# One decoder layer with 32 routed experts: refill order in three stages, norm 2, choice and last scatter reordered

## What was changed

SyncE: the refill order has three stages in place of two. Up to expert 5 it is as before; for experts 6 to 9 the shared refill is one expert ahead but behind the down refill; from expert 10 on it is in front of it. Two loads ahead of the loop change places. Norm 2: the second token tile is scaled first, the gains and low parts follow in another order, the query projection starts after two low parts in place of three, and one piece of the value projection stands where 26 idle transposes were. The copy of h into PSUM for tile 0 (`place_rows(0)`) moves behind the router, in place of 16 idle transposes; `ntop` is computed behind the choice. ScalarE loads the root's table behind the last gate, and the last scatter is written out in both branches.

```diff
@@ -469,11 +469,11 @@
                 sp.dma_start(bias_f[rows, 2 * D:3 * D], b2[0]).then_inc(bias_loaded, 16)
             sp.wait_ge(piece_used, len(PIECES))
             load_down(0, 0, 1)
-            sp.wait_ge(h_placed, 2)
-            load_extra(1, 1)
             sp.wait_ge(xo_done, XH)
             sp.wait_ge(router_done, 1)
             load_down(1, 1, 1)
+            sp.wait_ge(h_placed, 2)
+            load_extra(1, 1)
             sp.wait_ge(ranked, 1)
             for t in range(TT):
                 sp.wait_ge(part_ready[t], 2)
@@ -502,7 +502,7 @@
                 sp.wait_ge(down_used, e * 4 + 4)
                 load_whole_down(e + 2, odd)
 
-            deep = NE // 2
+            deep, near = 6, 10
             for n in range(2):
 
                 sp.wait_ge(up_used, n + 1)
@@ -529,12 +529,19 @@
                     refill_down(pair * 2 + odd, odd)
 
             refill_shared(deep, 0)
-            with sp.Fori(0, (NE - 4 - deep) // 2) as pair:
+            with sp.Fori(0, (near - deep) // 2) as pair:
                 for odd in range(2):
                     refill_first_units(pair * 2 + (deep + odd), odd)
                     refill_middle(pair * 2 + (deep + odd), odd)
+                    refill_down(pair * 2 + (deep + odd), odd)
                     refill_shared(pair * 2 + (deep + 1 + odd), 1 - odd)
-                    refill_down(pair * 2 + (deep + odd), odd)
+
+            with sp.Fori(0, (NE - 4 - near) // 2) as pair:
+                for odd in range(2):
+                    refill_first_units(pair * 2 + (near + odd), odd)
+                    refill_middle(pair * 2 + (near + odd), odd)
+                    refill_shared(pair * 2 + (near + 1 + odd), 1 - odd)
+                    refill_down(pair * 2 + (near + odd), odd)
 
 
             def refill_halves(e, odd):
@@ -810,10 +817,8 @@
             split_weights(AT[X_V1, 2], AT[X_Q0, 0])
             norm_stats(2, 1, h, in_rows(hn), residual_added(0))
             split_weights(AT[X_Q0, 0], AT[X_Q0, 2])
-            split_rows(2, pair_a, (0, 1))
-            split_weights(AT[X_Q0, 2], AT[X_Q0, 3])
-            split_rows(2, pair_a, (2, 3))
-            split_weights(AT[X_Q0, 3], AT[X_Q1, 0])
+            split_rows(2, pair_a, range(4))
+            split_weights(AT[X_Q0, 2], AT[X_Q1, 0])
             act.wait_ge(piece_used, done_count(X_V1))
             nc.scalar.activation(Vx[:, :, GW:2 * GW], banks(4, 6), ACT.Copy).then_inc(group_kept, 1)
             split_weights(AT[X_Q1, 0], AT[X_Q1, 3])
@@ -890,7 +895,7 @@
             act.wait_ge(table_ready, 2)
             for free in (actT_ready, sgT_ready):
                 act.sem_inc(free, 1)
-            def more_blocks(e):
+            def more_blocks(e, root_after=False):
                 count = act.value_load(tab[0:1, 0, bass.ds(e, 1)], min_val=0, max_val=T)
                 with act.If(count > SLOTS):
                     first = act.value_load(tab[0:1, 1, bass.ds(e, 1)], min_val=0, max_val=NE)
@@ -906,6 +911,8 @@
                                                  ACT.Copy).then_inc(m_actT, 1)
                             act.wait_ge(m_scattered, n)
                             act.sem_inc(m_closed, 1)
+                    if root_after:
+                        nc.scalar.activation(unused[:, :], eps[:, :], ACT.Sqrt)
 
             def gate(e):
                 act.wait_ge(glu_ready, e + 1)
@@ -930,11 +937,11 @@
             gate(NE - 2)
             keep_act(NE - 2)
             gate(NE - 1)
+            load_table(ACT.Sqrt, 6)
             keep_act(NE - 1, actT_last)
             keep_gated(NE - 2)
             keep_gated(NE - 1)
-            more_blocks(NE - 1)
-            load_table(ACT.Sqrt, 6)
+            more_blocks(NE - 1, root_after=True)
 
             for t in range(TT):
                 if t == 0:
@@ -1211,20 +1218,20 @@
                                 split_weights(AT[X_V1, 2], AT[X_V1, 2] + 1)
                 if norm == 2:
                     split_weights(AT[X_V1, 3], AT[X_V1, 3] + 1)
-                norm_gain(norm, 0)
-                norm_rows(norm, 1, h, hn)
-                if norm == 2:
-                    norm_gain(2, 1)
-                    split_weights(AT[X_Q0, 0], AT[X_Q0, 2])
+                    norm_rows(2, 1, h, hn)
+                    split_weights(AT[X_Q0, 0], AT[X_Q0, 1])
+                    for n in range(4):
+                        norm_gain(2, n)
+
                     rows_lo(pair_a, 0, 11)
+                    rows_lo(pair_a, 2, 13)
+                    split_weights(AT[X_Q0, 1], AT[X_Q0, 2])
                     rows_lo(pair_a, 1, 12)
-                    norm_gain(2, 2)
-                    norm_gain(2, 3)
-                    split_weights(AT[X_Q0, 2], AT[X_Q0, 3])
-                    rows_lo(pair_a, 2, 13)
                     rows_lo(pair_a, 3, 14)
-                    split_weights(AT[X_Q0, 3], AT[X_Q1, 0])
+                    split_weights(AT[X_Q0, 2], AT[X_Q1, 0])
                 else:
+                    norm_gain(norm, 0)
+                    norm_rows(norm, 1, h, hn)
                     for n in range(1, 4):
                         norm_gain(norm, n)
 
@@ -1298,7 +1305,6 @@
                     ins.then_inc(top_found, 1)
             link(ins)
             dve.wait_ge(top_found, 2)
-            nc.vector.tensor_scalar(ntop[:, :], top8[:, :, 0], -1.0, None, ALU.mult).then_inc(router_max, 1)
             link(nc.vector.tensor_copy(idx8f[:, :, :], idx8[:, :, :]))
             link(nc.vector.tensor_tensor(hits,
                                          iota_s[:, 0:NE].unsqueeze(1).unsqueeze(3).to_broadcast([P, TT, NE, TOPK]),
@@ -1307,6 +1313,7 @@
             with nc.allow_low_precision("a sum of at most one 1"):
                 nc.vector.tensor_reduce(sel[:, :, :], hits, axis=AX_X, op=ALU.add).then_inc(chosen, 1)
             dve.wait_ge(chosen, 1)
+            nc.vector.tensor_scalar(ntop[:, :], top8[:, :, 0], -1.0, None, ALU.mult).then_inc(router_max, 1)
 
             dve.wait_ge(ranked, 1)
             link(nc.vector.scalar_tensor_tensor(out=posm[:, :, 0:NE],
@@ -1535,7 +1542,7 @@
 
                 for p in range(4):
                     if split_before is not None and p in (0, 2):
-                        pe.wait_ge(pair_ready, split_before + (3 if p == 0 else 4))
+                        pe.wait_ge(pair_ready, split_before + (2 if p == 0 else 4))
                     feature_piece(g, p, bank, pair)
 
             pe.wait_ge(consts_ready, 2)
@@ -1663,15 +1670,9 @@
                         last.then_inc(rows_done, 1)
             token_piece(X_V1, 2, 4, pair_b)
             turn_rows(2, 0, hn)
-            token_piece(X_V1, 3, 4, pair_b)
             pe.wait_ge(residual_ready, 4)
             turn_rows(2, 1, hn)
-            for _ in range(26):
-
-                nc.tensor.transpose(ps[:, 2, 0:P], ident[:, :], ident[:, :])
-
-
-
+            token_piece(X_V1, 3, 4, pair_b)
             whole_group(X_Q0, 2, pair_a, split_before=10)
 
             def more_queries(p):
@@ -1774,8 +1775,6 @@
             pe.wait_ge(residual_ready, 8)
             place_rows(1)
             turn_rows(3, 1, hn)
-            pe.wait_ge(hnT_ready, 10)
-            place_rows(0)
             pe.wait_ge(hnT_ready, 12)
             pe.wait_ge(router_loaded, 32)
             pe.wait_ge(masks_ready, 9)
@@ -1793,9 +1792,7 @@
                 pe.sem_inc(free, 1)
             pe.wait_ge(loop_zeroed, 2)
 
-            for _ in range(16):
-
-                nc.tensor.transpose(ps[:, 4, 0:P], ident[:, :], ident[:, :])
+            place_rows(0)
             pe.wait_ge(chosen, 1)
             nc.tensor.matmul(ps[:, 7, P:P + NE], before_b[:, :], sel[:, 0, :], start=True, stop=True)
             nc.tensor.matmul(ps[:, 7, P + NE:P + 2 * NE], ones_b[:, :], sel[:, 0, :], start=True, stop=False)
@@ -2005,19 +2002,25 @@
             down_of_last(0, e, b_pick, actT, lambda: turn_act_of(e + 1))
             pe.wait_ge(actT_ready, e + 3)
             turn_gated(pickg_turned)
-            ahead = pe.mark_branch_hint_location()
             pe.wait_ge(y_ready, e + 2)
             down_of_last(2, e + 1, b_pick_last, actT_last, lambda: scatter_previous(e + 1))
             turn_gated(pickg_turned)
             count = pe.value_load(tab[0:1, 0, bass.ds(e + 1, 1)], min_val=0, max_val=T)
-            pe.br_cond(count <= SLOTS, "no_more_last", "more_last").branch_hint(ahead)
-            with nc.body("more_last", valid_engines=bass.OrderedEngineSet([pe.engine])):
+            def last_scatter():
+                pe.wait_ge(y_ready, NE + 1)
+                pe.wait_ge(sgT_ready, NE + 1)
+                scatter(sgT, y_sb, scattered, tile0_scattered)
+
+            pe.br_cond(count > SLOTS, "far_last", "usual_last")
+            with nc.body("usual_last", valid_engines=bass.OrderedEngineSet([pe.engine])):
+                last_scatter()
+                pe.br("all_scattered")
+            with nc.body("far_last", valid_engines=bass.OrderedEngineSet([pe.engine])):
```

(9 more changed lines are left out.)

## The computation

```python
h = x
hn = rmsnorm(h, ln_mix_g); proj = hn @ w_in            # 1024 x 3584
h = h + concat(moba_attention(...), hgrn2(...)) @ w_out
h = h + cross_attention(rmsnorm(h, ln_x_g), mem, ...)  # "norm 2": query, key, value, output
xn = rmsnorm(h, ln_moe_g)                              # "norm 3"
top_v, top_i = lax.top_k(xn @ w_router + b_router, 4)  # the choice
gates = softmax(top_v)
for e in range(32):      # rows of xn that chose e
    hcat = xn @ w1[e] + b1[e]                          # 1024 x 2048 f32, 8 MB
    act = glu * sigmoid(1.702 * glu) * (lin + 1)       # clamped at 7
    out += gate * (act @ w2[e] + b2[e])                # 1024 x 1024 f32, 4 MB
return rmsnorm(h + out, ln_f_g)
```

## The kernel as it stood

| | before |
|---|---|
| time, median of three | 1208.49 us |
| the profiled execution's own time / its span | 1208.2 us / 1206.4 us |
| TensorE busy | 1133.8 us (94%) |
| VectorE, ScalarE, GpSimd busy | 382.8, 255.7, 121.0 us |
| HBM read | 442.67 MB |
| chain of waits, by engine | TensorE 52%, DMA 40%, VectorE 6% |
| DMA wait of the expert loop in the chain, first and last | from 414.89 us, to 1193.56 us |
| ScalarE's last table load | from 1196.64 us, 1.28 us |
| last scatter (L1866) | from 1197.24 us |

### Its profile

How to read it: one execution, slowest core, us unless ns; L and a number is a source line. 1 busy time by engine, 2 the same in 40 slices (tenths; PEclk the granted TensorE clock), 3 DMA queues, 4 the chain that set the end, 5 groups by cost and what they waited for, 6 DMA issues and landing times.

```text
span 1206.4 us, 17783 instructions
## 1 busy us (share of the span) xinstructions
PE 1133.8 (94%) x7116; PEld 566.3 (47%) x7117; DVE 382.8 (32%) x771; ACT 255.7 (21%) x375; POOL 121.0 (10%) x98
## 2 busy tenths in 40 slices
PE   7999999998999999999999999999999989999986
PEld 7978887984334333333333333333343333333432
DVE  7987955436212111111112121111221221211112
ACT  7655344545201100000101010000110110100002
POOL 7442234432000000000000000000000000000000
PEclk9999999998999999999999999999999999999999
DMA  8643334978999999999999999989999999999996
GB/s 264 248 144 102 108 120 140 396 268 316 428 429 428 429 432 430 428 430 432 426 426 432 427 432 428 435 355 428 427 434 432 424 428 432 428 432 428 428 424 249
DMA packets 44780, 444.24 MB, mean 368 GB/s; under 512 B 5532, under 2 KB 5576, under 8 KB 24264
## 3 DMA queue, kind: packets, MB, share of 16 engines
q1 hardware_dynamic: 44744, 443.74, 88.9%
HBM read 442.67 MB, written 1.05 MB: 368 GB/s over the span
## 4 chain that ended last, share of the span: by engine, by line
PE 52%; DMA 40%; DVE 6%; ACT 1%; issue 1%; SPq 1%; POOLq 0%; DVEq 0%; ACTq 0%
DMA expert_ring<-in_w_dram 29%; PE ps L1834 23%; PE ps L1498 13%; DMA odd_up<-in_w_dram 10%; PE ps L1857 7%; PE ps L1866 2%; PE ps L1818 2%; PE ps L1592 1%; DVE w_lo L982 1%; PE ps L1712 1%; PE ps L1687 1%; DVE expert_ring L1095 1%; ACT front_ring L916 1%; PE ps L1842 1%; DVE odd_down L1134 0%
## 5 line engine op out<-in xcount | busy, mean ns | idle before, releaser
L1834 PE MATMUL ps<-expert_ring,front_ring 128*64 128x512 f32 x1264 | 290.0, 612 | 27.8 <-DMA expert_ring<-in_w_dram 26.8
L1834 PEld LDWEIGHTS ps<-expert_ring,front_ring 128*64 128x64 f32 x1264 | 90.7, 141 | 214.3 <-issue 171.5
L1418 DVE TENSOR_SCALAR front_ring<-ps 128x512 f32<-128x512 f32 x32 | 22.1, 692 | 412.8 <-PE ps L1760 412.8
L1834 PE MATMUL ps<-odd_up,front_ring 128*64 128x512 f32 x512 | 116.6, 609 | 7.3 <-DMA odd_up<-in_w_dram 7.0
L1857 PE MATMUL ps<-expert_ring,front_ring 128*64 128x512 f32 x528 | 117.4, 595 | 3.3 <-DMA expert_ring<-in_w_dram 1.7
L614 POOL TENSOR_TENSOR w_lo<-front_ring,w_hi 128x512 fp32r<-128x512 f32 x68 | 104.1, 1535 | 150.9 <-ACT w_hi L674 150.7
L912 ACT ACTIVATE front_ring<-front_ring 128x512 f32<-128x512 f32 x32 | 20.1, 629 | 451.3 <-DVE front_ring L1418 451.3
L1857 PE MATMUL ps<-odd_down,front_ring 128*64 128x512 f32 x496 | 110.1, 595 | 1.3 <-DMA odd_down<-in_w_dram 0.5
L641 POOL TENSOR_TENSOR odd_up<-front_ring,expert_ring 128x512 f32<-128x512 f32 x1 | 1.3, 1264 | 916.1 <-ACT front_ring L950 916.1
L674 ACT ACTIVATE w_hi<-front_ring 128x1024 fp32r<-128x1024 f32 x68 | 71.2, 1055 | 45.6 <-PE ps L1498 43.9
L1435 DVE CAST front_ring<-bias_rows 128x64 bf16 (+1 forms) x31 | 6.0, 195 | 234.5 <-PE ps L1857 234.5
(11 more groups left out here) (255 smaller groups left out, 1329.2 us busy)
## 6 DMA issues: line engine op xcount, KB each, us to landing
expert_ring<-in_w_dram SPq DMA_DIRECT2D x56, 2048.0 KB, 23.8
expert_ring<-in_w_dram SPq DMA_DIRECT2D x26, 4096.0 KB, 23.4
odd_up<-in_w_dram SPq DMA_DIRECT2D x14, 4096.0 KB, 25.0
odd_down<-in_w_dram SPq DMA_DIRECT2D x14, 4096.0 KB, 22.8
h<-in_w_dram SPq DMA_DIRECT2D x16, 1024.0 KB, 26.6
front_ring<-in_w_dram SPq DMA_DIRECT2D x16, 1024.0 KB, 25.8
front_ring<-in_w_in_dram SPq DMA_DIRECT2D x28, 512.0 KB, 4.2
odd_up<-in_w_dram SPq DMA_DIRECT2D x4, 2048.0 KB, 20.7
```

The lines of the kernel that those rows point to most:

```text
L1418: nc.vector.tensor_scalar_min(as_banks(glu), h_pair[:, :, :, 0], LIMIT).then_inc(glu_ready, 1)
L1834: last = nc.tensor.matmul(ps[64 * j:64 * j + 64, 4 + c, :], src[:, k, :], by_eights(unit, c, j), start=(k == 0), stop=False)
```

## Timing with the edit

The kernel needs nearly the same time, 0.4% less.

The changed kernel takes 1204.38 us (median of 8 runs, 1200.66 to 1205.81); the kernel before, run beside it, takes 1207.77 us (8 runs, 1206.81 to 1210.15). The ratio is 0.996, 95% interval 0.9946 to 0.9973: faster, by 3.3 to 6.5 us. The profiled execution took 1203.21 us, with a span of 1201.5 us against 1206.4 us.

A forecast was written before the change was run, and what follows sets the result against it. Expert loads bound the kernel, with DMA full in most of the loop: loading start, fixed bytes and idle DMA set the time. Gains 4.5 + 2.8 + 0.7 + 0.7 + 0.3 = 9.0 us gave 1199.5 us, range 1196.5 to 1204.5.

The forecast's parts named there:

- the expert loads: Expert loop: loads set the end; the new refill order removes idle DMA at expert 16, counted as 4.5 us.
- norm 2: Before the query projection: a needed piece replaces idle transposes and VectorE's work shortens; at most 3.8 us, counted as 2.8.
- the router: At norm 3: the second copy of h, 1.88 us, leaves the path to the router; about 0.7 us gained.
- the choice: Choice of experts behind the router: taking ntop (0.85 us) out of it gives 0.7 us.
- the end: After the expert loop: table load already overlaps a TensorE wait, last scatter may start a little earlier; 0.3 us.
- the three middle terms: Gains ahead of the expert loop: 2.8 us at norm 2, 0.7 at the router, 0.7 at the choice.
- the dry queue: At expert 16: SyncE sits behind the shared wait until 765.79; DMA share 0.41 over 8 us, 4.7 us lost.
- the down refill ahead of the next shared wait bridges the switch: Expert 6: its down refill goes out early, so the backlog bridges this switch; slack of experts 6 to 9 covers expert 10.
- the front: Norm 2 ahead of the query projection: at most 3.8 us earlier, counted as 2.8 because cross-attention also waits for weights.
- The two terms of the choice: From norm 3 to the choice: 0.7 us from moving the second copy of h, 0.7 us from moving ntop.

## Looking back

### Why the prediction was right in its direction and its main term, and too high in its sum

The forecast was 1199.5 us, 8 to 9 us faster, in a range of 1196.5 to 1204.5; measured were 1204.38 us, 3.4 us under the kernel before by the medians (3.3 to 6.5 by the interval of the ratio). That is 0.1 us inside the slow edge of the range: its width, and not the sum, takes the result in. The sum of 9.0 us counted 4.5 for the expert loads, 2.8 for norm 2, 0.7 and 0.7 for the router and the choice, and 0.3 for the end; the 4.2 us of the three middle terms did not arrive.

**The main cause.** The forecast said that the expert loads set the end, and that the old order left the DMA engines without work at expert 16, worth 4.5 us. That held. With the refill order alone changed the kernel took 1202.44 us against 1207.79 (ratio 0.9944, interval 0.9921 to 0.9967), and with everything but the refill order changed 1209.58 us (1.001, 0.9992 to 1.0029). So the gain is the refill order. The trace shows the dip (DMA share 0.41 over 8 us, 4.7 us lost) filled. The last wait for an expert load ended 4.74 us earlier (1193.60 to 1188.86); that it is so near 4.7 is in part luck, as the chosen mask came 1.0 us later and expert 0's up projection was 1.8 us shorter.

One reading in this step was off. The forecast put the dry queue to the wait for expert 16's shared slot, which ended at 765.79 us. But the DMA share was still 0.99 from 762 to 788 us. The kernel before ran dry behind the next wait, for expert 17's shared slot, with the down refill behind it:

```profile
767.08 25.79 SPq L409 DMA_DIRECT2D expert_ring<-in_w_dram  x2
793.14 0.33 SPq L427 DMA_DIRECT2D expert_ring<-in_w_dram  x1
```

The row joins two loads: the first, of 767.08, landed 24.2 us later, at 791.3, and the second, the shared one, went out only at 792.5. The DMA share was 0.33 from 788 to 790 us and 0.02 from 790 to 792.

**Why the new order has no dip.** The step "the down refill ahead of the next shared wait bridges the switch" held. With one switch moved to expert 6 and no middle stage the kernel took 1209.98 us, with a DMA share of 0.35 in 494 to 502 us; with the middle stage the share there is 1.05. By the second switch, at expert 10, enough work is queued: the shared refill is again in front of the down refill and is waited for just as long,

```profile
580.62 25.53 SPq L409 DMA_DIRECT2D expert_ring<-in_w_dram  x2
```

but the load issued at 580.6 now lands 34.6 us later, at 615.2, 9 us after the wait has ended at 605.8. No stretch there is short of loads (share 1.00 from 510 to 1150 us).

**The step that failed: the front, 2.8 us for norm 2.** The forecast took 3.00 us of idle transposes and a wait of 0.84 us out of norm 2, and kept 2.8 us of these 3.8. The query projection did start 3.56 us earlier (214.75 to 211.19). But I took 1 us off for weights arriving late where all of it had to go: the first piece of the output weights waits in the DMA queue behind 2 MB expert loads, ScalarE waits for it ahead of the first exponentials (it splits it at 230.70 us, against 231.06 before), and TensorE stands still for 3.07 us. Half of that stop is a second cause that this forecast did not have: VectorE's two scalings behind the exponentials met GpSimd's subtractions on this piece and the next, and took 2.20 us in place of 0.62. After that stop TensorE's granted clock averaged 0.70 from 236 to 240 us, and 24 matmuls took 3.86 us in place of 2.87. Norm 3 was reached 0.8 us later in relation to norm 2 (75.12 us against 74.31), not 2.8 earlier. The three profiled kernels with the old front took 74.31 or 74.32 us for this way; those with the new front and this order of loads took 73.63 us where the granted clock stayed at 1.00 behind a stop of 3.0 us, 75.12 and 75.17 where it fell to 0.7, and 76.95 where the stop was 4.0 us and the clock fell to 0.50. With that piece issued ahead of one expert load, the stop vanished, the way shrank to 71.40 us, and the kernel took 1199.14 us. So the lead was real, and the order of the DMA queue took it. The Trainium skill, "DMA: Bandwidth & Descriptors", section "Queues, rings and completion order", says that each DMA engine takes its descriptors in ring order; the trace agrees: from issue to landing the piece took 7.6 us in place of 12.3, 4.7 us less, with one 2 MB load behind it instead of in front, and 2 MB at the loop's 430 GB/s are 4.9 us.

**The two terms of the choice, 0.7 us each.** The forecast took the second copy of h (1.88 us of TensorE) out of the router's path, and `ntop` (0.85 us of VectorE) out of the way to the chosen mask. The router did start 0.7 us sooner after the residual's add (7.01 us before, 6.31 after), and ntop did leave the path, but from that add to the chosen mask it took 12.95 us against 13.04. VectorE's first small copy behind the index search waits until GpSimd's running subtraction is over: the ntop row of 0.85 us was mostly this wait (it ended at 286.23 us, GpSimd at 286.21), and behind the change the cast has it, at 1.54 us. So what the router gained, the longer wait took. With GpSimd held back until the choice was made, the cast took 0.17 us and the mask came after 11.58 us (the wait then fell on the instructions behind it, and the gather started 2.0 us later); with ntop put back in front, ntop took 1.52 us and the mask came after 13.00. The Trainium skill, "SBUF — State Buffer", section "Who interferes with whom", states that VectorE and GpSimd share a pair of ports, held for a whole instruction, and that copies, casts and tensor_scalar can need it while tensor_reduce cannot; the traces agree, since the cast and the tensor_scalars that met GpSimd's instruction were stretched (1.52 to 1.67 us for one of 0.16 to 0.20), and only until it ended, while a tensor_reduce (reading PSUM) that met GpSimd at 255.87 us took the same 0.69 us as without it.

**The end, 0.3 us, was sized too low.** The forecast gave 0.3 us to moving ScalarE's last table load forward and to writing out the last scatter in both branches. Between ScalarE's last copy and the last scatter TensorE lost 0.92, 1.53 and 1.82 us in the three profiled kernels with the old branch, and 0.15 us in all five with the scatter written out in both branches: 0.8 to 1.7 us gained. Three things changed there together, and no run takes them apart: each path has its own copy of the scatter, the usual path's code stands right behind the branch, and the branch hint is gone. The table load's move was rightly given little: before, the first square still waited 0.33 us for TensorE. With the scatter this early it would have been late by about 0.5 us (copy's end 1191.58, plus the old gap of 0.32, 1.28 for the load and 0.20 for its operation is 1193.38, and the square starts at 1192.90); that is worked out and was not run. The Trainium skill, "Runtime: NRT & Kernel Launch", section "Instruction fetch mechanics", warns that a taken branch whose target is not among the instructions already fetched makes the engine wait for a fetch; the gap behind the old branch fits that, but no run here looked at fetches.

**What stays open.** Kernels with the same front reach norm 2 at different times: the third residual add starts at 198.81, 199.87 and 201.72 us in three profiled executions with the old front. Expert 0's up projection took 13.95 to 15.72 us with the old front, and 13.95 to 16.37 us with the new one: it took 13.95 or 13.96 us in the four kernels whose granted clock was 1.00 in its first 6 us, and 15.68 to 16.37 in the four where it averaged 0.59 to 0.71. Why the clock differs between them is not known. This spread of some 3 us is as large as the front's own terms, so its net effect is told from the distances inside one trace and not from the times. Whether the new front is a small loss in time (the refill order alone gave 1202.44 us, the whole change 1204.38, with overlapping intervals) is not settled. Nor was the new order of the two loads ahead of the loop run by itself.

### What to carry to other kernels

When DMA sets the end, count the microseconds without queued loads: an in-order issuer that waits for one late slot holds back refills whose slots are long free. Here a reordering brought no gap where a large refill went out between two such waits, or where the loads already queued outlasted the wait. An earlier start of TensorE is worth only what the next load's place in the DMA queue allows; look at what was queued ahead of the piece that is needed next. And a short instruction with a long duration is a wait to be explained, not a cost to be moved: look at what the engine beside it is doing until it ends.

### What the runs showed of the hardware

- VectorE's small instructions on SBUF operands (cast 128x16, tensor_scalar 128x2 or 128x64) stood still while GpSimd ran a 128x1024 subtraction: 1.54, 1.52, 1.67 us in place of 0.16 to 0.20. Two tensor_scalar of 128x256 took 2.20 us in place of 0.62. An index search of 0.18 us in the same place kept its length.
- Between ScalarE's last copy and TensorE's scatter behind a conditional branch stood 0.9 to 1.8 us, differing between three kernels, when the scatter's code was shared by both paths and stood behind the rarer path's body, and 0.15 us in five kernels when the usual path's own copy stood right behind the branch.
- After 3.07 us without a matmul, the next 4 us had a mean granted clock of 0.70, between the two levels of 1.2 and 2.4 GHz; 24 matmuls cost 1.0 us more. In another kernel a stop of 3.0 us was followed by a clock of 1.00, and in a third one of 4.0 us by 0.50.
